# First weight tile of the next stage split ahead, at shared addresses, in a hybrid decoder step

**Trace summary.** The page is one execution under the profiler, slowest core; times in us unless marked ns, Lnnn a source line. Parts: engine busy times, 40 slices in busy tenths (PEclk is TensorE's granted clock), DMA queues, the critical chain, the costliest instruction groups (busy, mean ns, idle before and its releaser), DMA issues. The chain is left out here.

```text
span 6269.7 us, 107522 instructions
## 1 busy us (share of the span) xinstructions
PE 6068.6 (97%) x45435; PEld 5588.4 (89%) x45435; DVE 3270.6 (52%) x4861; ACT 1743.6 (28%) x2178; POOL 370.2 (6%) x247
## 2 busy tenths in 40 slices
PE   7999989999999999899999999999899999999998
PEld 7878879999999999899999999999888888888886
DVE  3565552232321233367866777777655555555554
ACT  3333322222221222222244443333322222222221
POOL 1000000000000000000056600000000000000000
PEclk9999999999999999999999999999999999999999
DMA  2111122222233433322234433333344444444442
GB/s 96 41 43 45 38 78 91 88 102 84 98 113 112 139 118 131 106 74 81 103 138 171 164 124 121 121 121 121 116 136 126 126 126 125 126 125 126 126 126 96
DMA packets 367120, 680.62 MB, mean 109 GB/s; under 512 B 222416, under 2 KB 229584, under 8 KB 335952
## 3 DMA queue, kind: packets, MB, share of 16 engines
q1 hardware_dynamic: 359744, 656.85, 32.4%
q10 hardware_dynamic: 7056, 19.00, 0.8%
HBM read 562.40 MB, written 113.37 MB: 108 GB/s over the span
## 5 line engine op out<-in xcount | busy, mean ns | idle before, releaser
L2321 PE MATMUL ps<-va_vh,va_h_parts 128*128 128x512 f32 x2560 | 1007.1, 393 | 23.9 <-DVE va_h_parts L140 23.9
L2325 PE MATMUL ps<-va_vl,va_h_parts 128*128 128x512 f32 x2560 | 1015.5, 397 | 0.0
L2393 DVE TENSOR_TENSOR va_y<-va_y,ps 128x512 f32<-128x512 f32 x640 | 440.4, 688 | 773.0 <-PE ps L2325 773.0
L2323 PE MATMUL ps<-va_vh,va_h_parts 128*128 128x512 f32 x2048 | 814.4, 398 | 0.0
L2321 PEld LDWEIGHTS ps<-va_vh,va_h_parts 128*128 128x128 f32 x2560 | 484.0, 189 | 137.4 <-issue 24.2
L2325 PEld LDWEIGHTS ps<-va_vl,va_h_parts 128*128 128x128 f32 x2560 | 482.2, 188 | 114.1
L140 DVE TENSOR_TENSOR ah_ul<-ah_u,ah_uh 128x1024 fp32r<-128x1024 f32 (+1 forms) x288 | 428.8, 1489 | 268.8 <-ACT ah_uh L1964 215.1
L1090 PE MATMUL ps<-rwkv_hn_high,ret_wh 128*128 128x288 f32 x1664 | 494.3, 312 | 16.0 <-DVE ret_wl L140 16.0
L1091 PE MATMUL ps<-hn_low,ret_wh 128*128 128x288 f32 x1664 | 472.2, 298 | 0.0
L2323 PEld LDWEIGHTS ps<-va_vh,va_h_parts 128*128 128x128 f32 x2048 | 383.7, 187 | 95.2
L1797 PE MATMUL ps<-hn_high,ah_uh 128*128 128x288 f32 x1536 | 431.6, 297 | 3.4 <-DVE ah_ul L140 3.2
(11 more groups left out here) (416 smaller groups left out, 13558.5 us busy)
## 6 DMA issues: line engine op xcount, KB each, us to landing
va_v<-peer_v SPq DMA_DIRECT2D x256, 512.0 KB, 3.7
ah_u<-peer_u SPq DMA_DIRECT2D x160, 512.0 KB, 5.0
ret_w<-w_ret SPq DMA_DIRECT2D x48, 1024.0 KB, 4.9
ah_u<-peer_u SPq DMA_DIRECT2D x48, 1024.0 KB, 5.1
h_kept<-ah_h SPq DMA_DIRECT2D x128, 288.0 KB, 2.1
gates<-ah_stage SPq DMA_DIRECT2D x12, 3072.0 KB, 9.7
va_h<-h_kept SPq DMA_DIRECT2D x128, 288.0 KB, 3.2
va_g<-gates SPq DMA_DIRECT2D x128, 288.0 KB, 4.0
```

Of the source, the lines that this page charges most:

```text
L2321: done = pe.matmul(Z[bank], mine, high, start=(j == 0), stop=False)
L2323: pe.matmul(Z[bank], hx[:, s, j, 2 * T - TP + P * m:2 * T - TP + P * m + P], high, start=False, stop=False)
L2325: done = pe.matmul(Z[bank], mine, lows, start=False, stop=(j == R - 1))
L2393: dve.tensor_tensor(part, part, Z[bank], ALU.add).then_inc(added, 1)
```

**Starting point.**

| | us |
|---|---|
| measured, median of three | 6273.43 |
| the profiled execution's own time | 6271.76 |
| its span | 6269.7 |
| TensorE (PE) busy | 6068.6 (97%) |
| VectorE (DVE) busy | 3270.6 (52%) |
| ScalarE (ACT) busy | 1743.6 (28%) |
| granted TensorE clock, mean | 0.987 |
| retention's first product on PE | at 931.24 |
| merge's first product on PE | at 1786.84 |

**Computes.**

```python
hn = rmsnorm(x, norm1)
z_a, q_b, k_b, v_b, g_b, g_merge = jnp.split(hn @ w_in, IN_SPLITS, axis=-1)
o_a, shift_new, wkv_new = rwkv7_branch(z_a, ...)      # time mixing
o_b, ret_new = retention_branch(q_b, k_b, v_b, g_b, ret0, pos)
gate_a, gate_b = jnp.split(jax.nn.sigmoid(g_merge), 2, axis=-1)
x = x + (gate_a * (o_a @ w_pa) + gate_b * (o_b @ w_pb)) @ w_out
x = x + peer(rmsnorm(x, norm2), peer_wq, peer_keys, peer_u, peer_v)
```

**Modification.** The high and low buffers of time mixing are moved so that retention and merge can use the same two tensors; retention and merge also share one raw buffer. Time mixing treats retention's first tile as one more tile of its own list: it loads it, ScalarE and VectorE split it, and retention starts its products without a wait and splits from tile 1 on. Retention does the same for the first gate tile of the merge, and also loads the raw weights of the second; the merge's start in four quarters is gone. Since both raw buffers are free at a block's start, the first load of a block no longer waits for a split.

```diff
@@ rwkv_stage
-        wh, wl = (ctx.enter_context(nc.sbuf_tensor("rwkv_" + n, [P, 2, DC, P], F32R)) for n in ("wh", "wl"))
...
+        K.weights_at = K.hn_high_at + 2 * 4 * DC * T + 4 * 2 * DC
+        sb("gap", [P, (K.weights_at + 8 * DC * P - nc.sbuf_base) // 4])
+        wh, wl = (ctx.enter_context(nc.sbuf_tensor("rwkv_" + n, [P, 2, DC, P], F32R)) for n in ("wh", "wl"))
+        K.tile_high, K.tile_low = wh, wl
...
+        ahead = tiles + [("next", 0)]
...
-                if n < len(tiles):      # load, high (ScalarE), lows (VectorE)
-                    x, j = tiles[n]
+                if n < len(ahead):
+                    x, j = ahead[n]
...
+                        if x == "next":
+                            src = a["w_ret"][0, 0]
@@ ret_stage
+        sb("gap", [P, (K.weights_at - nc.sbuf_base) // 4])
+        sb("weights", [P, 3, 2, DC, P])
+        raw = nc.alloc_sbuf_tensor_at("ret_w", [P, 2, DC, P], F32, offset=K.weights_at)
+        wh, wl = K.tile_high, K.tile_low
+        K.tile_raw = raw
...
+        ahead = tiles + [("G", K.gates_made), ("G", K.gates_made + 1)]
+        SPLIT = len(tiles) + 1
...
-                    if n >= 2:
-                        sp.wait_ge(split_l, n - 1)
+                    if n >= 3:
+                        sp.wait_ge(split_l, n - 2)
...
-            load(0)
             load(1)
...
+            sp.wait_ge(w_in[1], 8 * len(ahead))
...
-                    if c == 0:
-                        pe.wait_ge(split_l, n + 1)
+                    if c == 0 and n:
+                        pe.wait_ge(split_l, n)
...
-            part(0)                     # ScalarE and VectorE
             part(1)
@@ out_stage (merge)
+        sb("weights", [P, 3, 2, DC, P])
+        raw, high, lows = K.tile_raw, K.tile_high, K.tile_low
...
-            for q in range(4):
-                sp.dma_start(raw[:, 0, 4 * q:4 * q + 4, :], lead[:, 4 * q:4 * q + 4, :]).then_inc(quarter_in[q], 16)
-            load(1)
...
-                    if u == 0 and c % 4 == 0:
-                        pe.wait_ge(lead_l, c // 4 + 1)
...
-            for q in range(4):
-                act.wait_ge(quarter_in[q], 16)
-                act.copy(high[:, 0, 4 * q:4 * q + 4, :], raw[:, 0, 4 * q:4 * q + 4, :]).then_inc(lead_h, 1)
             part(1)
...
-            for q in range(4):
-                dve.wait_ge(lead_h, q + 1)
-                k = slice(4 * q, 4 * q + 4)
-                low(dve, lows[:, 0, k, :], raw[:, 0, k, :], high[:, 0, k, :]).then_inc(lead_l, 1)
             part(1)
```

More of the change, by code:

```diff
@@ L253, in rwkv_stage @@
         lo0, lo1, lo2 = sb("lo0", [P, T]), sb("lo1", [P, T]), sb("lo2", [32, T])
-        kk, ksq, cs, cse = sb("kk", [P, T]), sb("ksq", [P, T]), sb("cs", [P, T]), sb("cse", [P, T])
+        kk, ksq, cs = sb("kk", [P, T]), sb("ksq", [P, T]), sb("cs", [P, T])
+        K.weights_at = K.hn_high_at + 2 * 4 * DC * T + 4 * 2 * DC
+        sb("gap", [P, (K.weights_at + 8 * DC * P - nc.sbuf_base) // 4])
+        wh, wl = (ctx.enter_context(nc.sbuf_tensor("rwkv_" + n, [P, 2, DC, P], F32R)) for n in ("wh", "wl"))
+        K.tile_high, K.tile_low = wh, wl
+        cse = sb("cse", [P, T])
         sg, at, winc, gg = sb("sg", [P, T]), sb("at", [P, T]), sb("winc", [P, T]), sb("gg", [P, T])
@@ L386, in load @@
                     else:
-                        if x == "g":
+                        if x == "next":
+                            src = a["w_ret"][0, 0]
+                        elif x == "g":
                             src = a["w_ga"][j] if j < DC else a["w_gb"][j - DC]
@@ L478, in high @@
             def high(n):
-                if n < len(tiles):
-                    x, j = tiles[n]
+                if n < len(ahead):
+                    x, j = ahead[n]
                     m = min(LORA - P * j, P) if x == "l" else P
@@ L964, in ret_stage @@
         NT = NRC + 1
-        raw = sb("w", [P, 2, DC, P])
-        wh, wl = sb("wh", [P, 2, DC, P], F32R), sb("wl", [P, 2, DC, P], F32R)
         vf = sb("vf", [P, 2, T])
@@ L972, in ret_stage @@
         vt = sb("vt", [P, NRC + 1, VH])
+        kd = sb("kd", [P, NRC, P])
+        sb("gap", [P, (K.weights_at - nc.sbuf_base) // 4])
[3 more added lines that the diff above has]
+        K.tile_raw = raw
         sm = sb("sm", [P, NRC + 1, RC])
-        kd = sb("kd", [P, NRC, P])
         kds = sb("kds", [TS, NSEQ, P])
@@ L1186, in part @@
             def part(n):
-                if n < len(tiles):
+                if n < SPLIT:
                     if n >= 2:
                         act.wait_ge(made, n - 1)
-                    act.wait_ge(w_in[n % 2], 16 * (n // 2) + 16)
+                    act.wait_ge(w_in[n % 2], 16 * ((n + 1) // 2))
                     act.copy(wh[:, n % 2, :, :], raw[:, n % 2, :, :]).then_inc(split_h, 1)
@@ L1263, in part @@
             def part(n):
-                if n < len(tiles):
-                    dve.wait_ge(split_h, n + 1)
+                if n < SPLIT:
+                    dve.wait_ge(split_h, n)
                     low(dve, wl[:, n % 2, :, :], raw[:, n % 2, :, :], wh[:, n % 2, :, :]).then_inc(split_l, 1)
-            part(0)
             for n in range(1, 6):
@@ L1379, in out_stage @@
         first = {x: units.index((x, 0)) for x in "abo"}
+        assert nc.sbuf_base == K.weights_at
+        sb("weights", [P, 3, 2, DC, P])
+        raw, high, lows = K.tile_raw, K.tile_high, K.tile_low
         oa_at = nc.sbuf_base
@@ L1385, in out_stage @@
         bl = nc.alloc_sbuf_tensor_at("mo_ob_low", [P, DC, T], F32R, offset=K.hn_at)
-        raw, high, lows = (sb(n, [P, 2, DC, P], dt) for n, dt in (("w", F32), ("high", F32R), ("low", F32R)))
         side, spare = sb("side", [P, 2, T]), sb("spare", [P, 2, T])
@@ L1392, in out_stage @@
         w_in, side_in = [sem("w_in0"), sem("w_in1")], [sem("side_in0"), sem("side_in1")]
-        lead_h, lead_l = sem("lead_high"), sem("lead_low")
-        quarter_in = [sem(f"lead_ob_x_quarter{q}_in") for q in range(4)]
+        quarter_in = [sem(f"ob_x_quarter{q}_in") for q in range(4)]
         oa_in, oa_high, oa_low = sem("oa_in"), sem("oa_high"), sem("oa_low")
@@ L1417, in load @@
                     src = weights[x][j]
-                if u >= 2:
-                    sp.wait_ge(split_l, u - 1)
+                if u >= 3:
+                    sp.wait_ge(split_l, u - 2)
                 sp.dma_start(raw[:, u % 2, 0:deep[x], :], src).then_inc(w_in[u % 2], 16)
@@ L1431, in save @@
                 sp.dma_start(K.x1[:, j, :], x1[:, j, :]).then_inc(saved, 16)
-            g = units[0][1]
-            lead = a["w_ga"][g] if g < DC else a["w_gb"][g - DC]
-            for q in range(4):
-                sp.dma_start(raw[:, 0, 4 * q:4 * q + 4, :], lead[:, 4 * q:4 * q + 4, :]).then_inc(quarter_in[q], 16)
-            load(1)
             for q in range(2):
@@ L1505, in part @@
                     act.wait_ge(made, u - 1)
-                act.wait_ge(w_in[u % 2], 16 * ((u + 1) // 2))
+                    act.wait_ge(w_in[u % 2], 16 * (u // 2))
                 act.copy(high[:, u % 2, 0:deep[x], :], raw[:, u % 2, 0:deep[x], :]).then_inc(split_h, 1)
-            for q in range(4):
-                act.wait_ge(quarter_in[q], 16)
-                act.copy(high[:, 0, 4 * q:4 * q + 4, :], raw[:, 0, 4 * q:4 * q + 4, :]).then_inc(lead_h, 1)
             part(1)
@@ L1522, in _ @@
                 for c in ob_chunks(x, j):
-                    act.wait_ge(quarter_in[c // 4], 32)
+                    act.wait_ge(quarter_in[c // 4], 16)
                     act.copy(bh[:, c, :], ob[:, c, :]).then_inc(ob_high, 1)
@@ L1570, in _ @@
                     dve.wait_ge(made, u + 1)
-                    dve.wait_ge(quarter_in[j // 4], 48)
+                    dve.wait_ge(quarter_in[j // 4], 32)
                     own = halves(x1[:, j, :])
```

**Estimate beforehand.** The prediction took TensorE, busy for 97% of the span, to set the pace in all three blocks. From 6273.4 us it took off 13.5 us of idle time and added 0.4 us of work: 6260.3 us, range 6256.5 to 6264.

**After the run.** Change in run time: -0.21%.

| | before | changed |
|---|---|---|
| median of 20 runs each, us | 6274.04 | 6262.11 |
| lowest to highest, us | 6268.27 to 6280.35 | 6256.21 to 6267.13 |
| the profiled execution's own time, us | 6271.76 | 6258.54 |
| its span, us | 6269.7 | 6256.7 |
| TensorE (PE) busy, us | 6068.6 | 6067.9 |

The ratio of the changed kernel to the kernel before is 0.9979, with a 95% interval of 0.9973 to 0.9984. On the 6273.43 us of before that is 13.2 us less (10.0 to 16.9). The interval reaches to both sides of 0.2%. TensorE's busy time is the same within 0.7 us, so what went is time in which it stood still.

The account below looks back on a forecast made before the run.

Parts of the forecast that it names:

- Only a part of each gap can go: Before retention's and the merge's first products: 9.1 and 4.4 us of TensorE's idle time go, about 7 us remain at each.
- All of it lies on the path that sets the end: At both block starts: the whole 13.5 us shortens the kernel, since TensorE is the bottleneck on either side.
- The added work costs 0.4 us: Ends of time mixing and retention: added load, copy and subtraction cost 0.4 us in time mixing's last pair, no wait in retention.
- The clock gives nothing more, as the slow stretch of 5 to 6 us only moves, by 1 us or so in its length: Restarts behind the barriers: gap still loses the clock; slow stretch of some 5 to 6 us moves, length changing 1 us or so.

**Why the prediction was right, and what it missed.**

The main cause of the measured outcome is idle time of TensorE taken out at the two block starts. Its gap before retention's first product fell from 16.05 to 7.13 us and the one before the merge's from 11.54 to 6.97 us, 13.5 us in all, and the kernel got 13.2 us faster (ratio 0.9979, 0.9973 to 0.9984). With retention's first tile put back behind the barrier alone, its gap was 16.25 us again and 4.4 us of the gain were left; with the merge's put back alone, its gap was 11.55 us again and 8.8 us were left (intervals of some 6 us to either side); with both put back at the new addresses the kernel took 1.0002 times the time of before (0.9993 to 1.0011).

- **Only a part of each gap can go.** The prediction took as the new start the first instruction behind each barrier, at 922.04 and 1782.43 us, and got 9.1 + 4.4 = 13.5 us. Measured were 8.9 and 4.6 us. Reading the gap's whole 27.6 us as the gain would have been twice too much: 7.1 and 7.0 us of it are the barrier with the last stores, and they remain.
- **All of it lies on the path that sets the end.** Right. TensorE's busy time hardly moved (6068.6 to 6067.9 us) and everything behind the merge starts earlier by the same amount; the span from there to the end is the same within 0.12 us.
- **The added work costs 0.4 us.** Nothing speaks for more. The wait in time mixing's chain that it could lengthen grew by 0.2 us over all pairs, and the last product of time mixing came at 915.08 us against 915.19. That point lies anywhere from 913.5 to 917.1 us in eight traces of this and related kernels, so a cost of 0.4 us can't be told from none.
- **The clock gives nothing more, as the slow stretch of 5 to 6 us only moves, by 1 us or so in its length.** That the clock is still lost was right: 0.60 in the first 4 us of retention. The size was off. The restarts of retention and merge ran 3.2 and 3.6 us at 0.50 in one trace of the changed kernel and 5.7 and 3.2 us in another, against 4.6 and 5.8 us before. In the first of these traces each restart was about 1.0 us quicker for it. With both gaps filled by matmuls whose result nobody reads the clock stayed at 1.00, and the kernel was 3.1 us faster still, though within the intervals. The Trainium skill, "TensorE: Matmul & The Clock Gate", Part 1 on the clock gate, says that the number of matmuls that the same kernel runs at the low rate at its start differs from run to run. At retention's restart the traces agree: 3.2 us in one and 5.7 us in the other of the same kernel.
- **What the prediction left out** is that retention has stretches of low clock of its own, one in each of its eight heads, whose length isn't the same in every trace. In the changed kernel they came to 37.5 us against 30.7 us, and retention took 845.9 us against 844.1 us in spite of the quicker restart. Paired matmul by matmul, retention lost 1.6 us in each of two heads whose low stretch was 3.4 us longer. The merge was 1.2 us shorter at the same time, 1.0 us of it at its quicker restart, so that the sum came out at the 13.0 us of the two profiled executions. That these parts, +1.9 and -1.2 us, nearly cancel was not foreseen, and so far the closeness of the sum is luck. That the time at low clock makes the difference in retention's length is shown by eight traces of this and related kernels (34.9 us of it with 843.3 us of length, 48.0 us with 849.3 us); that the earlier start makes it longer is not.
- **The range**, 6256.5 to 6264, held 6262.11 us. The point, 6260.3 us, is 0.9979 times the 6273.4 us it started from. The interval of the ratio, 0.9973 to 0.9984, reaches to both sides of the 0.2% mark, which fits chances of 0.54 for beyond it and 0.44 for within.

**What to carry to other kernels.**

When a block begins with a wait for its first tile, split the idle time in front of its first product at the first instruction that any engine issues behind the barrier: what lies behind that point can be taken out by loading and converting the tile in the block before, and what lies ahead of it can't. Here that was 13.5 of 27.6 us, and it needed no more than buffers at the same addresses in both blocks and one more turn of a loop that already ran. The rows of the turns that already ran for the earlier tiles give a bound for the price of the added one: here none of them made TensorE wait for longer than 0.6 us.

**What the hardware showed that was not expected.**

TensorE's clock also falls while it is busy. In each head of retention the records show a stretch at 0.50 with PE busy 10.00 of 10.00 us. The timeline of the changed kernel at the first such place, where the clock is 0.50 from 1041.4 to 1048.2 us:

```profile
1040.81 1.96 PE L1170 MATMUL ps<-ret_qd,ret_r 128*128 128x8 f32 x11
1042.62 0.59 PE L1102 MATMUL ps<-rwkv_hn_high,rwkv_wh 128*128 128x288 f32 x1
1043.01 0.44 PE L1103 MATMUL ps<-hn_low,rwkv_wh 128*128 128x288 f32 x1
...
1050.07 0.29 PE L1103 MATMUL ps<-hn_low,rwkv_wh 128*128 128x288 f32 x1
```

Just before and in its beginning TensorE was on a row of matmuls with only 8 moving columns, and the large products behind them then took 0.44 us instead of 0.29. That these small matmuls bring the clock down is not shown: no run changed them. The sum over the eight heads ranged from 30.7 to 44.4 us in eight traces of six kernels, which with the restart moved retention by up to 6.0 us, nearly half of what this change brings.

The spread between runs of one kernel (6256.21 to 6267.13 us for the changed one) goes with the clock as well: its nine runs with a mean granted clock of 0.988 took 6256.21 to 6262.61 us, its three with 0.986 took 6264.52 to 6267.13 us. Retention is not all of that: in two traces of the changed kernel it took 845.9 and 845.4 us, while the span went the other way, from 6256.7 to 6259.2 us. A gain of this size shows in a single pair of traces by its idle rows, and in the times only by the medians of many runs.
